# Attention rows: from a fold and a multiply on VectorE to scaled copies on ScalarE and adding transposes on TensorE

## The chip, the cores and the metric

The program runs on one core of one Trainium2 chip. The metric is the device time of one execution in microseconds; lower is better. A core has five engines that run their own instruction streams and wait for each other through semaphores: TensorE (PE, and PEld for its weight loads), VectorE (DVE), ScalarE (ACT), GpSimd (POOL) and SyncE (SP, here for DMA issues).

## The reference, cut to what matters

One layer of a streaming encoder over 2048 prompt tokens and 64 decode tokens (with 1024 cached keys). The part that the change touches is the sparse attention: 16 query heads in 4 groups of 4 share 4 key/value heads of width 64; each query attends to the 256 admissible keys that an indexer picks, with a relative-position bias.

```python
logits = jnp.einsum('bqhgd,bqkhd->bqhgk', qg, k_sel) * (HEAD_DIM ** -0.5)
...
logits = jnp.where(valid[:, :, None, None, :], logits + bias, -jnp.inf)
p = jax.nn.softmax(logits, axis=-1)
o = jnp.einsum('bqhgk,bqkhd->bqhgd', p, v_sel)
...
y_a = (o * jax.nn.silu(g_attn)) @ w_attn_out
```

The kernel doesn't gather keys: it takes the logits over all keys and adds a mask that leaves the picked ones.

## The kernel before, in words

The program is a chain of stages: front, gates and indexer, attention, branches, output. The change lies in `attention_stage` (lines 1556 to 1991) and its plan, `AttentionPlan` (from line 1446).

**Units.** A unit `u` is one group of heads `g` and one tile `t` of 128 queries; tile 16 is the decode tile of 64 queries. There are 4 x 17 = 68 units. Within a group the tiles are taken in the order 0, 15, 1, 14, ..., 7, 8, 16, a short one and a long one by turns: tile `t` has `t + 1` blocks of 128 keys.

**Steps.** A unit's key blocks are taken in pairs, and one pair is one step; 308 steps of pairs in all. In a step TensorE turns the blocks of pair `s` (line 1823), takes up to four chunks of scores for later units (lines 1807 and 1808) and multiplies pair `s - 2` with the values (line 1842). Each engine's loop over `plan.steps` is its order of work; nothing else orders it. Products are kept to fp32 accuracy by splitting numbers in a high part and a remainder. For the values this gives two halves: the matmuls of line 1842 leave, for every head, 64 rows from the high parts of the values and 64 rows from their remainders in one bank, `acc`.

**One step on the other engines.**
- VectorE: `masked` (line 1952) adds the mask or bias to each chunk of scores out of its bank and keeps a minimum; then the remainder of the turned blocks, `plo` (line 1986); then `rows` and `columns` where a unit ends.
- ScalarE: the cast of the turned blocks, `phi` (line 1912), which waits for TensorE's turning; the exponentials of units whose chunks are masked (line 1893), which also sum into `total`; then the copy of `acc` (line 1920) two steps behind a unit's last pair.
- GpSimd: splits queries and keys and prepares `near`, the bias of the last 256 keys (lines 1749, 1751, 1768, 1769).

**A unit's end.** With L its last pair: in step L+2 ScalarE copies `acc` to `accs` (line 1920). The next unit's first multiplication into `acc` waits for that copy. In step L+3 TensorE turns the four heads of `accs` to rows (line 1853, four transposes of 128x128); VectorE takes the reciprocal of `total` (line 1960), folds the two halves (line 1964, 512 columns of PSUM to 256) and multiplies by the reciprocal (line 1967). In step L+4 TensorE turns the 256 columns back (line 1862, two transposes), and VectorE multiplies by the gate (line 1975); SyncE stores the result.

**The ring.** Chunks of scores, `rows` and `columns` share three PSUM banks by turns. The n-th use of a bank waits until the use three places before has been read; before the change all readers are VectorE's, and one semaphore, `s_ring`, counts them:

```python
def ring_free(key):
    if plan.slot[key] >= plan.RING:
        pe.wait_ge(s_ring, plan.slot[key] - plan.RING + 1)
```

Of the kernel before, what the change touches and what calls it, by code (L numbers as in the profile page):

```python
# [25 lines left out]
P = 128  # L26
# [1419 lines left out]
class AttentionPlan:  # L1446
# [9 lines left out]
    def __init__(self):  # L1456
# [63 lines left out]
        self.slot = {}  # L1520
        for s in self.steps:
            for key in ([("max",) + x for x in self.chunks_at[s]] + [("rows", u) for u in self.rows_at[s]]
                        + [("cols", u) for u in self.cols_at[s]]):
                self.slot[key] = len(self.slot)
# [23 lines left out]
    def final(self, u, h):  # L1548

        return self.slot[("max", u, h, len(self.chunks(u)) - 1)]  # L1550
# [5 lines left out]
def attention_stage(nc, mem, x, out, scr):  # L1556
# [11 lines left out]
    with ExitStack() as ctx:  # L1568
# [10 lines left out]
                           + [([P, Q4], F32)] * 2 + [([P, GW], F32)] * 2  # L1579
# [21 lines left out]
        s_acc, s_ri, s_fold = sem("acc"), sem("ri"), sem("fold")  # L1601
# [13 lines left out]
        def _(sp):  # L1615
            def group(g):
# [5 lines left out]
                if g >= 2:  # L1622
                    end = NTL * (g - 1) - 1
                    sp.wait_ge(s_rp, plan.final(end, GROUP - 1) + 1)
                    sp.wait_ge(s_near, GROUP * (end + 1))
# [30 lines left out]
            def masks_of(u):  # L1656
                t = units[u][1]
                at, width = score_offset(t) // 2, keys_of(t)[1]
                if u >= 3:
                    sp.wait_ge(s_ring, plan.final(u - 3, GROUP - 1) + 1)  # L1660
                sp.dma_start(masks[u % 3][:, 0:width].bitcast(F32), scr["mk"][:, at:at + width // 2]).then_inc(s_mk[u % 3], 16)

            def gates(u):
                g, t = units[u]
                n = plan.queries(u)
                if u >= 3:
                    sp.wait_ge(s_ring, plan.slot[("cols", u - 3)] + 1)
# [3 lines left out]
            def store(u):  # L1671
                g, t = units[u]
                n = plan.queries(u)
                sp.wait_ge(s_ring, plan.slot[("cols", u)] + 1)
# [19 lines left out]
        def _(pool):  # L1694
# [50 lines left out]
            def queries(u):  # L1745
                pool.wait_ge(s_q[u % 2], 32 * (u // 2 + 1))
                if u >= 3:
                    pool.wait_ge(s_rp, plan.final(u - 3, GROUP - 1) + 1)
# [4 lines left out]
            def nears(u, piece=None):  # L1753
# [7 lines left out]
                for h in range(GROUP):  # L1761
# [3 lines left out]
                    if e >= 2:  # L1765
                        pool.wait_ge(s_ring, plan.final(u if h >= 2 else u - 1, (h + 2) % GROUP) + 1)
# [16 lines left out]
        def _(pe):  # L1783
            def ring_free(key):
                if plan.slot[key] >= plan.RING:
                    pe.wait_ge(s_ring, plan.slot[key] - plan.RING + 1)
# [69 lines left out]
            def columns(u):  # L1856
# [30 lines left out]
        def _(act):  # L1887
            def exps(u, h):
# [3 lines left out]
                act.wait_ge(s_ring, plan.final(u, h) + 1)  # L1892
# [11 lines left out]
            for s in plan.steps:  # L1904
# [18 lines left out]
        def _(dve):  # L1923
# [8 lines left out]
            def masked(u, h, c):  # L1932
# [16 lines left out]
                if c:  # L1949
                    dve.wait_ge(s_ring, plan.slot[("max", u, h, c - 1)] + 1)  # L1950
# [5 lines left out]
            def rows(u):  # L1956
                n = plan.queries(u)
                src = bank(("rows", u))[0:n, :].rearrange("p (h s d) -> p h d s", h=GROUP, s=2)
                mine = orow[u % 2][0:n, :].rearrange("p (h d) -> p h d", h=GROUP)
# [612 lines left out]
```

## Time and profile before

| | |
|---|---|
| Time, median of 3 runs | 3480.4 us (3471.67 to 3483.89) |
| The profiled execution | 3479.13 us, span 3477.5 us |
| Busy over the span | PE 94%, PEld 87%, DVE 77%, ACT 42%, POOL 30% |
| Attention stage | about 1860 to 2845 us from the start |
| Mean granted TensorE clock | 0.98 of full speed |

The profile is of one execution. Busy time counts an engine's instructions, not its waits; a matmul's duration is longer than the distance at which matmuls follow each other, because they are pipelined. The figures in brackets behind an instruction are its engine's idle time before it and what ended it.

### The profile page before, as it was taken

The numbers are of one execution on the slowest core, as the hardware profiler recorded it, in microseconds if no ns is written. First come the engines' busy times: TensorE is split into PE (matmuls) and PEld (weight loads), VectorE is DVE, ScalarE is ACT, GpSimd is POOL, SyncE is SP. The second block draws the span as 40 slices with busy tenths as digits, with TensorE's granted clock in tenths as the row PEclk, the third lists the DMA queues.
The fourth block names the chain that finished last, engine by engine and source line by source line (L and its number), as shares of the span: only waits on it lengthen the run. The fifth ranks groups of instructions, "written<-read, shape, count | busy, mean of one in ns | idle before, by whom it ended". The sixth has DMA issues, their size and how long they took to land. (4 is left out here: it accounts for less than half of the span.)

```text
span 3477.5 us, 50401 instructions
## 1 busy us (share of the span) xinstructions
PE 3268.8 (94%) x19461; PEld 3008.9 (87%) x19461; DVE 2691.2 (77%) x4071; ACT 1466.0 (42%) x1961; POOL 1037.6 (30%) x885
## 2 busy tenths in 40 slices
PE   6999999999999999999998999898999989999998
PEld 3889888999999899999996777777777779989987
DVE  2432788998989899999995888898898875886444
ACT  2312567988930100010004666676676650323121
POOL 2222111453335300000003443543533324664200
PEclk9999999999999999999999999999999999999999
DMA  7265534545555643344444322323221235667443
GB/s 262 76 181 161 150 118 130 165 148 191 174 187 183 250 151 145 141 170 156 166 147 109 91 56 65 80 56 86 57 61 52 58 112 179 202 210 267 136 145 112
DMA packets 381524, 485.53 MB, mean 140 GB/s; under 512 B 49296, under 2 KB 304464, under 8 KB 379685
## 3 DMA queue, kind: packets, MB, share of 16 engines
q1 hardware_dynamic: 324133, 288.19, 27.7%
q10 hardware_dynamic: 46960, 152.90, 12.5%
q0 software_dynamic: 10256, 42.23, 3.0%
q8 instruction: 95, 1.56, 0.2%
q14 instruction: 80, 0.66, 0.1%
HBM read 301.98 MB, written 184.13 MB: 140 GB/s over the span
## 5 line engine op out<-in xcount | busy, mean ns | idle before, releaser
L1126 PE MATMUL psum<-ha,gt 128*128 128x352 f32 x8136 | 1350.9, 324 | 5.1 <-DVE ha L1402 3.6
L1126 PEld LDWEIGHTS psum<-ha,gt 128*128 128x128 f32 x8136 | 1321.1, 188 | 8.7 <-DVE ha L1402 3.8
L1438 DVE SCALAR_TENSOR_TENSOR cv<-cv,vecs,cv 128x1056 f32<-128x1056 f32 (+1 forms) x480 | 607.7, 1346 | 0.0
L1912 ACT CAST at<-psum 128x1024 fp32r<-128x1024 f32 (+2 forms) x308 | 288.9, 938 | 318.8 <-PE psum L1823 318.5
L1986 DVE TENSOR_TENSOR at<-psum,at 128x1024 fp32r<-128x1024 f32 (+2 forms) x308 | 345.9, 1127 | 80.2 <-ACT at L1912 78.3
L1823 PE MATMUL psum<-ident,at 128*128 128x128 f32 (+1 forms) x2320 | 346.5, 276 | 39.8 <-ACT at L1893 30.3
L1842 PE MATMUL psum<-at,at 128*128 128x512 f32 (+1 forms) x1160 | 343.2, 399 | 27.3 <-ACT at L1920 26.8
L1823 PEld LDWEIGHTS psum<-ident,at 128*128 128x128 f32 (+1 forms) x2320 | 275.8, 143 | 102.3 <-ACT at L1893 37.7
L703 PE MATMUL psum<-br,br 128*128 128x352 f32 x2016 | 340.6, 330 | 14.9 <-DVE br L2359 10.7
L703 PEld LDWEIGHTS psum<-br,br 128*128 128x128 f32 x2016 | 334.0, 192 | 18.6 <-issue 12.0
L777 DVE TENSOR_SCALAR_CACHE_REDUCE gl<-gt,gl 128x1792 bf16<-128x1792 f32 (+8 forms) x263 | 337.7, 1350 | 1.2
L1257 ACT ACTIVATE gt<-psum 128x1056 f32<-128x1056 f32 x80 | 84.0, 1050 | 591.6 <-PE psum L1126 591.6
L1893 ACT ACTIVATE at<-at,at 128x2048 f32<-128x2048 f32 (+16 forms) x272 | 325.8, 1201 | 10.7 <-DVE at L1952 10.7
L748 ACT ACTIVATE gl<-gt,gl 128x2048 bf16<-128x2048 f32 (+6 forms) x224 | 314.0, 1404 | 16.3 <-DVE gl L793 12.5
L1807 PE MATMUL psum<-at,at 128*128 128x512 f32 (+5 forms) x688 | 294.1, 428 | 14.2 <-DVE at L1967 7.2
L1769 POOL TENSOR_TENSOR at<-at,at 128x256 f32<-128x256 f32 (+2 forms) x272 | 177.7, 657 | 425.9 <-DVE at L1952 425.1
L1097 POOL TENSOR_TENSOR gt<-gt,ones 128x1024 fp32r<-128x1024 f32 x60 | 123.1, 2052 | 602.5 <-PE psum L1126 602.5
L1952 DVE CUSTOM_DVE_ANT_0 at<-psum,at,at 128x512 f32<-128x512 f32 (+5 forms) x416 | 270.7, 675 | 29.7 <-PE psum L1808 25.0
L1842 PEld LDWEIGHTS psum<-at,at 128*128 128x128 f32 x1160 | 207.8, 192 | 70.7 <-issue 24.3
L1808 PE MATMUL psum<-at,at 128*128 128x512 f32 (+5 forms) x688 | 252.1, 367 | 0.0
L1380 DVE SCALAR_TENSOR_TENSOR gt<-gt,wi,gt 128x768 f32<-128x768 f32 (+10 forms) x168 | 187.3, 1124 | 44.6 <-ACT gt L1321 36.9
L1321 ACT ACTIVATE gt<-psum 128x640 f32<-128x640 f32 (+10 forms) x192 | 153.8, 802 | 102.2 <-PE psum L1181 84.1
(253 smaller groups left out, 4143.3 us busy)
## 6 DMA issues: line engine op xcount, KB each, us to landing
scratch_ws<-gt SPq DMA_DIRECT2D x112, 512.0 KB, 4.0
gt<-scratch_ws ACTq DMA_DIRECT2D x110, 512.0 KB, 5.0
gt<-in_w_in_dram SPq DMA_DIRECT2D x60, 512.0 KB, 5.8
scratch_gm<-gt ACTq DMA_DIRECT2D x32, 528.0 KB, 3.0
br<-scratch_gm ACTq DMA_DIRECT2D x32, 528.0 KB, 3.8
scratch_m<-br POOLq DMA_DIRECT2D x32, 528.0 KB, 5.1
at<-scratch_q SPq DMA_DIRECT2D x128, 128.0 KB, 2.9
scratch_u<-gl POOLq DMA_DIRECT2D x16, 528.0 KB, 4.2
```

Source lines behind the costliest of these rows:

```text
L703: last = self.nc.tensor.matmul(self.psum[b][:, j, 0:W // 3], w[b][:, c, :], a[:, c, j * (W // 3):(j + 1) * (W // 3)], start=(c == 0 and k ...
L748: nc.scalar.activation(junks[(done + k) % 2][:, 0:keys_of(t)[1]], part_of(scores, t), ACT.Sign, bias=cells["candidate"][:, j:j + 1].bitcas ...
L777: nc.vector.tensor_scalar(junks[k % 2][:, 0:keys_of(t)[1]], part_of(scores, t), threshold[:, j:j + 1].bitcast(F32), None, compare, ALU.add ...
L1126: return nc.tensor.matmul(of[:, j, 0:W // 3], part[:, c, :], a[:, c, j * (W // 3):(j + 1) * (W // 3)], start=(c == 0 and k == 0), stop=(c ...
L1438: ins = nc.vector.scalar_tensor_tensor(to[:, 0:width], mine[:, k_:k_ + width], tap, to[:, 0:width], ALU.mult, ALU.add)
L1807: nc.tensor.matmul(bank(key)[:, 0:w], qhi[u % 3][:, at:at + P], kst[g % 2][:, key0:key0 + w], start=True, stop=False)
L1823: last = nc.tensor.transpose(turned[j % 2][:, k, h * n:(h + 1) * n], row_of(u)[0:n, h, b * P:(b + 1) * P], mem.ident[0:n, 0:n])
L1842: last = nc.tensor.matmul(acc[:, 0:n], vst[g % 2][:, v, :], of[:, k, 0:n], start=(part == 0 and b == 0), stop=(part == 1 and b == plan.blo ...
L1893: nc.scalar.activation(mine, mine, ACT.Exp, bias=least[0:n, u % 3, h, c:c + 1], scale=-1.0, accum_out=total[0:n, u % plan.SUMS, h:h + 1]). ...
L1912: nc.scalar.copy(phi[j % 3][:, 0:len(mine), 0:n], turned[j % 2][:, 0:len(mine), 0:n]).then_inc(s_phi, 1)
L1952: nc.vector.tensor_tensor_reduce(out=row_of(u)[0:n, h, k:k + w], in0=bank(key)[0:n, 0:w], in1=other, scale=-1.0, scalar=least[0:n, u % 3, ...
L1986: nc.vector.tensor_tensor(plo[j % 3][:, 0:len(mine), 0:n], turned[j % 2][:, 0:len(mine), 0:n], phi[j % 3][:, 0:len(mine), 0:n].bitcast(F32 ...
```

## The change

- ScalarE takes over the reading of `rows`: four activations of 128x128 per unit (function Copy), one for each head, with that head's column of the reciprocal as scale, from the bank into `orow`. `orow` now holds both halves side by side (512 columns instead of 256). They stand in ScalarE's step L+3 behind the exponentials and ahead of the copy of `acc`.
- VectorE keeps the reciprocal alone in `rows`; the fold and the multiply go.
- TensorE's `columns` turns both halves and adds them in the bank: four matmuls with `is_transpose` per unit instead of two, the second of each pair with `start=False`.
- The ring's readers are now two engines, so the plan keeps for each use what was there before (`former`), VectorE's reads are counted without `rows` (`taken`), and ScalarE's in a semaphore of their own, `s_norm`, four per unit.

```diff
@@ AttentionPlan
+        self.slot, self.taken, self.former, keys = {}, {}, {}, []
...
+                if len(keys) >= self.RING:
+                    self.former[key] = keys[-self.RING]
+                self.slot[key] = len(keys)
+                keys.append(key)
+                if key[0] != "rows":
+                    self.taken[key] = len(self.taken)
@@ buffers
-                           + [([P, Q4], F32)] * 2 + [([P, GW], F32)] * 2
+                           + [([P, Q4], F32)] * 4
@@ tensor
             def ring_free(key):
-                if plan.slot[key] >= plan.RING:
-                    pe.wait_ge(s_ring, plan.slot[key] - plan.RING + 1)
+                former = plan.former.get(key)
+                if former is not None and former[0] == "rows":
+                    pe.wait_ge(s_norm, GROUP * (former[1] + 1))
+                elif former is not None:
+                    pe.wait_ge(s_ring, plan.taken[former] + 1)
...
                 ring_free(("cols", u))
-                pe.wait_ge(s_ring, plan.slot[("rows", u)] + 1)
+                pe.wait_ge(s_norm, GROUP * (u + 1))
                 for c in range(2):
-                    last = nc.tensor.transpose(bank(("cols", u))[:, c * n:(c + 1) * n], orow[u % 2][0:n, c * P:(c + 1) * P], mem.ident[0:n, 0:n])
+                    for part in range(2):
+                        last = nc.tensor.matmul(bank(("cols", u))[:, c * n:(c + 1) * n], orow[u % 2][0:n, part * GW + c * P:part * GW + (c + 1) * P], mem.ident[0:n, 0:n],
+                                                start=(part == 0), stop=(part == 1), is_transpose=True)
@@ scalar, behind the step's exponentials
+                for u in plan.rows_at[s]:
+                    n = plan.queries(u)
+                    act.wait_ge(s_ri, u + 1)
+                    act.wait_ge(s_rp, plan.slot[("rows", u)] + 1)
+                    if u >= 2:
+                        act.wait_ge(s_rp, plan.slot[("cols", u - 2)] + 1)
+                    mine = orow[u % 2][0:n, :].rearrange("p (s h d) -> p h s d", s=2, h=GROUP)
+                    for h in range(GROUP):
+                        nc.scalar.activation(mine[:, h], bank(("rows", u))[0:n, h * P:(h + 1) * P].rearrange("p (s d) -> p s d", s=2), ACT.Copy,
+                                             scale=rinv[0:n, u % 2, h:h + 1]).then_inc(s_norm, 1)
@@ vector, rows
+                if u >= 2:
+                    dve.wait_ge(s_norm, GROUP * (u - 1))
                 nc.vector.reciprocal(rinv[0:n, u % 2, :], total[0:n, u % plan.SUMS, :]).then_inc(s_ri, 1)
-                dve.wait_ge(s_rp, plan.slot[("rows", u)] + 1)
-                if u >= 2:
-                    dve.wait_ge(s_rp, plan.slot[("cols", u - 2)] + 1)
-                nc.vector.tensor_reduce(mine, src, axis=AX.X, op=ALU.add).then_inc(s_fold, 1)
-                dve.wait_ge(s_ri, u + 1)
-                dve.wait_ge(s_fold, u + 1)
-                nc.vector.tensor_tensor(mine, mine, rinv[0:n, u % 2, :].unsqueeze(2).to_broadcast([n, GROUP, HD]), ALU.mult).then_inc(s_ring, 1)
```

Elsewhere waits on `s_ring` count `plan.taken[...]` instead of `plan.slot[...]`, with the same meaning.

## Rows read from the trace of the kernel before

**Rows 1.** Windows, attention: us, busy PE, PEld, DVE, ACT, POOL, then PEclk, DMA.
```profile
1893.00:2845.00 952.00, 865.16 (x5162) 710.25 (x5161) 817.03 (x1901) 621.55 (x891) 380.27 (x526) 0.98 0.24 63
```

**Rows 2.** Waits there: who waited <- for whom: us, times, longest.
```profile
ACT at L1912 <- PE psum L1823: 317.8, 211, 5.2
...
DVE at L1986 <- ACT at L1912: 75.0, 52, 3.3
...
PE psum L1823 <- ACT at L1893: 28.0, 16, 2.8
PE psum L1842 <- ACT at L1920: 26.8, 23, 2.9
...
PEld psum L1862 <- DVE at L1967: 13.5, 21, 1.7
...
PEld psum L1807 <- DVE at L1967: 10.9, 18, 1.4
PE psum L1823 <- DVE at L1986: 9.0, 19, 0.8
```

**Rows 3.** Line 1967 (min/median/max ns), and its group (us, mean ns).
```profile
L1967 DVE TENSOR_TENSOR at<-at,at x68: 418/426/2384, 1893.3 to 2840.3; 128x256 f32<-128x256 f32 x64, 64x256 f32<-64x256 f32 x4
...
L1967 DVE TENSOR_TENSOR at<-at,at 128x256 f32<-128x256 f32 x64 | 36.3, 567 | 6.7
```

**Rows 4.** ScalarE's groups by form: busy us, mean ns; last, line 2134, min/median/max ns.
```profile
L1920 ACT COPY at<-psum 128x512 f32<-128x512 f32 x64 | 37.1, 579 | 7.8 <-PE psum L1842 7.6
...
L364 ACT ACTIVATE fr<-fr,rstd 128x1024 f32<-128x1024 f32 x17 | 19.4, 1147 | 26.4 <-DVE rstd L445 26.4
...
L1920 ACT COPY at<-psum 128x256 f32<-128x256 f32 x4 | 1.5, 376 | 1.1 <-PE psum L1842 1.1
...
L1896 ACT ACT_TABLE_LOAD x1 | 1.3, 1283 | 4.0 <-PEq L136 4.0
...
L2134 ACT ACTIVATE bn<-psum,bn x6: 554/556/559, 3002.1 to 3148.7; 128x352 f32<-128x352 f32 x6
```

**Rows 5.** Timeline at the rows of one unit of tile 5: start, us, what.
```profile
2284.93 0.60 PE L1853 MATMUL psum<-ident,at 128*128 128x128 f32 x4
...
2285.86 0.17 DVE L1960 RECIPROCAL at<-at 128x4 f32<-128x4 f32 x1
...
2286.71 0.43 DVE L1967 TENSOR_TENSOR at<-at,at 128x256 f32<-128x256 f32 x1
...
2286.90 1.02 ACT L1912 CAST at<-psum 128x1024 fp32r<-128x1024 f32 x1 [1.18 <-PE psum L1823]
...
2287.87 0.38 PE L1862 MATMUL psum<-ident,at 128*128 128x128 f32 x2
...
2288.09 0.60 PE L1823 MATMUL psum<-ident,at 128*128 128x128 f32 x4
```

**Rows 6.** Timeline at the rows of one unit of tile 9.
```profile
2087.62 0.19 ACT L1893 ACTIVATION_READ_ACCUMULATOR at<-at,at 128x1 f32 x1
...
2087.71 1.00 ACT L1912 CAST at<-psum 128x1024 fp32r<-128x1024 f32 x1
2087.83 0.19 PEld L1807 LDWEIGHTS psum<-at,at 128*128 128x128 f32 x1 [0.39 <-DVE at L1967]
```

**Rows 7.** Timeline where the decode unit is followed by tile 0.
```profile
2128.07 0.59 ACT L1920 COPY at<-psum 128x512 f32<-128x512 f32 x1
...
2129.34 0.16 DVE L1960 RECIPROCAL at<-at 64x4 f32<-64x4 f32 x1
...
2129.44 1.09 PE L1842 MATMUL psum<-at,at 128*128 128x512 f32 x4
...
2131.19 0.30 PE L1853 MATMUL psum<-ident,at 128*128 128x128 f32 x1 [0.66 <-DVE at L1967]
```

**Rows 8.** Timeline where tile 15 is followed by tile 1.
```profile
2159.42 0.17 DVE L1960 RECIPROCAL at<-at 128x4 f32<-128x4 f32 x1
...
2160.34 1.09 PE L1842 MATMUL psum<-at,at 128*128 128x512 f32 x4
```

More of the change, by code:

```diff
@@ L1518, in __init__ @@
         self.group_at = {self.last[per * (g - 1) + 3] if g else self.begin: g for g in range(KV)}
-        self.slot = {}
+        self.slot, self.taken, self.former, keys = {}, {}, {}, []
         for s in self.steps:
@@ L1548, in final @@
     def final(self, u, h):
-        return self.slot[("max", u, h, len(self.chunks(u)) - 1)]
+        return ("max", u, h, len(self.chunks(u)) - 1)
     def pair(self, s):
@@ L1600, in attention_stage @@
         s_rp, s_ring, s_pad, s_exp, s_turn, s_phi, s_plo, s_pv = (sem(n) for n in ("rp", "ring", "pad", "exp", "turn", "phi", "plo", "pv"))
-        s_acc, s_ri, s_fold = sem("acc"), sem("ri"), sem("fold")
+        s_acc, s_ri, s_norm = sem("acc"), sem("ri"), sem("norm")
         SET = 3
@@ L1623, in group @@
                     end = NTL * (g - 1) - 1
-                    sp.wait_ge(s_rp, plan.final(end, GROUP - 1) + 1)
+                    sp.wait_ge(s_rp, plan.slot[plan.final(end, GROUP - 1)] + 1)
                     sp.wait_ge(s_near, GROUP * (end + 1))
@@ L1659, in masks_of @@
                 if u >= 3:
-                    sp.wait_ge(s_ring, plan.final(u - 3, GROUP - 1) + 1)
+                    sp.wait_ge(s_ring, plan.taken[plan.final(u - 3, GROUP - 1)] + 1)
                 sp.dma_start(masks[u % 3][:, 0:width].bitcast(F32), scr["mk"][:, at:at + width // 2]).then_inc(s_mk[u % 3], 16)
@@ L1666, in gates @@
                 if u >= 3:
-                    sp.wait_ge(s_ring, plan.slot[("cols", u - 3)] + 1)
+                    sp.wait_ge(s_ring, plan.taken[("cols", u - 3)] + 1)
                 sp.dma_start(ga[u % 3][:, :, 0:n],
@@ L1673, in store @@
                 n = plan.queries(u)
-                sp.wait_ge(s_ring, plan.slot[("cols", u)] + 1)
+                sp.wait_ge(s_ring, plan.taken[("cols", u)] + 1)
                 sp.dma_start(scr["a"][g * GW:(g + 1) * GW, t * P:t * P + n].rearrange("(c p) t -> p c t", p=P),
@@ L1747, in queries @@
                 if u >= 3:
-                    pool.wait_ge(s_rp, plan.final(u - 3, GROUP - 1) + 1)
+                    pool.wait_ge(s_rp, plan.slot[plan.final(u - 3, GROUP - 1)] + 1)
                 nc.gpsimd.tensor_copy(qhi[u % 3][:], qraw[u % 2][:]).then_inc(s_query, 1)
@@ L1765, in nears @@
                     if e >= 2:
-                        pool.wait_ge(s_ring, plan.final(u if h >= 2 else u - 1, (h + 2) % GROUP) + 1)
+                        pool.wait_ge(s_ring, plan.taken[plan.final(u if h >= 2 else u - 1, (h + 2) % GROUP)] + 1)
                     if width > n and h < 2:
@@ L1891, in exps @@
                 mine = row_of(u)[0:n, h, 0:width]
-                act.wait_ge(s_ring, plan.final(u, h) + 1)
+                act.wait_ge(s_ring, plan.taken[plan.final(u, h)] + 1)
                 nc.scalar.activation(mine, mine, ACT.Exp, bias=least[0:n, u % 3, h, c:c + 1], scale=-1.0,
@@ L1949, in masked @@
                 if c:
-                    dve.wait_ge(s_ring, plan.slot[("max", u, h, c - 1)] + 1)
+                    dve.wait_ge(s_ring, plan.taken[("max", u, h, c - 1)] + 1)
                 dve.wait_ge(s_rp, plan.slot[key] + 1)
```

3 lines of the change are left out of this document (removed).

## The prediction

> **What bounds the kernel now.** I read the page's busy table first: TensorE is busy 94% of the span, so what counts is TensorE's time. The diff touches the attention stage alone, so next come the windows of that stage: of 952 us TensorE is busy 865 and VectorE 817, while ScalarE has 622, a third of it free [rows 1]. The reader is to see two things: TensorE has only 87 us to give back, and VectorE, from which work is taken, is the second busiest, not the first. Then the waits of that stage. ScalarE's idle time is nearly all waiting for the turned blocks [rows 2]; TensorE's own idle splits into ScalarE's exponentials and the copy of the output sum (28.0 and 26.8 us), the remainder of the turned blocks (9.0), and the multiply of line 1967, for which the weight loads stood 13.5 + 10.9 = 24.4 us [rows 2]. That last one is the only wait that the change aims at directly. Last, the timeline around single units, because these waits depend on order more than on totals.
>
> **Removed.** VectorE's fold and multiply: from the end of the reciprocal (2285.86 + 0.17 = 2286.03) to the end of the multiply (2286.71 + 0.43 = 2287.14) is 1.11 us [rows 5]. The multiply has a median of 0.426 us but a mean of 0.567 and a longest of 2.384 [rows 3], so 68 x 0.14 = 9.6 us more are delays of single ones. Together 68 x 1.11 + 9.6 = 85 us off VectorE, 817 to about 732.
>
> **Added to TensorE.** Two more turning matmuls of 128 columns in each of 68 units, 136 in all. Their price is the pitch in the stream, not the duration of one. Two of line 1862 start at 2287.87 and the next group at 2288.09, 0.22 us for two, 0.11 each [rows 5]; 136 x 0.11 = **+15 us**. Nothing covers it: TensorE is the busiest engine, and these stand in its queue ahead of the next step's blocks. The second of each pair adds into the bank instead of overwriting; no row shows a turning matmul that adds. From below I take 0.11, as reading and writing the same columns can't be cheaper than writing them; from above the whole duration of one, 0.38 - 0.11 = 0.27 us, which would make 37. I take 0.11, since line 1842's adding matmuls run in groups of four in 1.09 us [rows 7] without such a gap.
> By the Trainium skill (TensorE: Matmul & The Clock Gate, Part 4: PE-mode transpose) a 128x128 transpose took about 275 ns in one kernel's context; priced so, the 136 would be an estimated 37 us and the sum below +40. The trace has about that duration but less than half of it as pitch, and the pitch decides here.
>
> **Added to ScalarE.** Four operations a unit, each 128x128 out of PSUM, scaled from a column. From the copies of 512 and 256 columns, (579 - 376) / 256 = 0.79 ns a column and a fixed 173 ns [rows 4]. Line 2134 reads PSUM too, with a column as operand, and needs 556 ns for 352 columns where the line gives 452: 104 ns for the column [rows 4]. So one is 173 + 101 + 104 = 378 ns. Successive operations overlap by 0.10 us (the read at 2087.62 ends at 2087.81, the next starts at 2087.71) [rows 6], so four take 0.38 + 3 x 0.28 = 1.2 us. Bounds: without the column's 0.10 it is 0.27 + 3 x 0.17 = 0.8; with no overlap 4 x 0.38 = 1.5. Over 68 units 82 us, ScalarE 622 to 704: by its total it has room. What counts is where they stand in its queue: behind the step's exponentials, ahead of the copy of another unit's sum and of the next step's turned blocks.
>
> **Moved: the release of the bank.** Before, the slot came free 1.11 us after the reciprocal. Now ScalarE waits for that same reciprocal, which still stands behind VectorE's remainders, then needs 0.06 + 1.2: 1.26 us. So the slot is not freed earlier, but 0.15 later; at 2287.29 instead of 2287.14 [rows 5]. TensorE was waiting in about 30 units (39 waits, some of both kinds): +4. Two exceptions. Where the multiply was held up, ScalarE's version is not; of the 9.6 us about 7 stood on TensorE's path: -7. And where ScalarE is still busy with exponentials (tiles 8 to 10, eight units) the slot comes late: they end at 2087.81, the slot would be free at 2089.0, and TensorE was ready at 2087.83 - 0.39 = 2087.44; it waits 1.6 instead of 0.4 [rows 6]. About +1 each: +8. Together **+5 us**.
>
> **Queued behind the new wait.** The next cast of turned blocks (line 1912) starts at 2286.90 now and at 2287.3 then [rows 5]; over all units I estimate 0.8 us of delay on average, 55 us in all. I cost it at nothing: the cast's products are multiplied two steps later, VectorE is free for its remainder 1.1 us sooner, and ScalarE falls idle again before the next cast (211 such waits [rows 2]). Without that cover it would be up to 55. The copy of the sum (line 1920) has no such cover where the next unit has a single pair: it then stands in the same step behind the four operations. Ahead of tile 0 it ends at 2128.66 now; with the reciprocal ending at 2129.50 it would end at 2129.50 + 1.26 + 0.58 = 2131.34, and TensorE multiplies at 2129.44: 1.9 us late, of which 0.66 is a wait that stands there anyway [rows 7]. Where tile 1 follows tile 15 the reciprocal ends at 2159.59, the copy would end at 2161.43, TensorE multiplies at 2160.34: 1.1 us [rows 8]. Three of the first kind and four of the second: 3 x 1.3 + 4 x 1.0 = **+8 us**.
>
> **What VectorE's relief gives.** Just behind these seven places a second unit's reciprocal no longer stands behind a fold and multiply; 0.6 us each: **-4 us**. Elsewhere VectorE caused TensorE at most the 9.0 us at line 1823 [rows 2], some more at the bank slots. But its own idle time is mostly waiting for ScalarE's casts (75.0 us [rows 2]), and where VectorE is ahead already its relief buys nothing. I take **-6 us**, between 0 and -15.
>
> **The sum.** 15 + 5 + 8 - 4 - 6 = +18 us. The profiled execution took 3479.1 us (span 3477.5), 1.3 below the median of 3480.4. 3479.1 + 18 = **3497 us**. A measurement can tell about 0.3%, 10.4 us.
>
> **Rivals.**
> A, forecast: TensorE pays the transposes and the slots come no earlier. Its own range, with the four operations between 1.0 and 1.35 us: 3488 to 3511. Chance 0.50.
> B, the other side: the reciprocal comes earlier. If VectorE, 85 us lighter, runs ahead of the remainders so that the reciprocal is done when the rows arrive, the slot is free 1.2 us after them and most of the 24.4 us goes, with it VectorE's 9: 15 - 24 - 9 + 4 = -14, 3465 us. It decides from where the reciprocal ends on average 0.5 us earlier against the rows than now (it ends 0.50 after them, at 2286.03 against 2285.53 [rows 5]). For it: VectorE at 86% is a queue that one can expect to shorten everywhere. Against: it waits for ScalarE in between, and that resets it. Chance 0.15.
> C, even: a burst of 0.8 to 1.0 us turns the +5 into about -6 and the +8 into 6, and the relief reaches 10: 15 - 6 + 6 - 4 - 10 = +1, 3480 us. For it: ScalarE's fixed part is the least known. Chance 0.22.
> D, ScalarE becomes the hold-up: a burst of 1.5 makes the +5 into 22 and the +8 into 10, relief 3: 15 + 22 + 10 - 4 - 3 = +40, 3519 us. The same result comes if the adding transposes cost 0.27. Chance 0.10.
> E, each change between exponential and scaled copy loads a table: 1.283 us twice in 68 units [rows 4] is 174 us more on ScalarE ahead of the casts and copies; if about 100 of them reach TensorE, beside the 18, it is 3479 + 18 + 100 = 3597 us. Against: line 364 scales by a column with the same function between squares and square roots, 17 times in 1147 ns [rows 4], without a load of its own. Chance 0.03.
>
> **How the numbers follow.** The time is A's, 3497. The range takes in C and D and leaves out most of B and E: 3470 to 3521. Slower by over 0.3% (above 3490.8): most of A, D and E, 0.55. Within 0.3%: C and the low end of A, 0.28. Faster: B and a little of C, 0.17.
>
> **What would show it.** In the profile after: TensorE's busy time in the stage up by 10 to 20 us; groups of four at the columns with 0.43 us to the next group (right) or over 0.6 (wrong, toward D). ScalarE's four operations in 1.2 us, their first starting at the reciprocal's end rather than at the rows' end. Waits of the casts' followers: TensorE's waits for the copy at line 1920 up from 26.8 us by about 8, and waits for the scaled copies of some 25 to 30 us where those for line 1967 stood. VectorE's busy time down by 80 to 90 us with little of it seen in the span. I am wrong if the first of the four operations waits for the rows instead of the reciprocal in most units (B), or if table loads stand between them (E).

## The result and the profile after

The changed kernel took 3494.6 us (median of 9 runs, 3493.2 to 3507.9) against 3478.7 for the kernel before (9 runs, 3469.6 to 3485.5): a ratio of 1.0059, 95% interval 1.0042 to 1.0075, or some 16 us slower. The forecast was 3497, slower, and its range 3470 to 3521; the time lies 2.4 us below the forecast and inside the range. But two of the forecast's terms missed their sizes, one carried the wrong sign and one cost was put at nothing; these errors cancel nearly in full.

The profiled execution after took 3507.9 us, 13 above its own median. Its attention stage starts at 1888.3 us instead of 1879.9. Nothing in the code ahead of it changed, and in a second profile of the same kernel the stage starts at 1878.8 (granted clock 0.979 for the whole, 0.976 in the first). So these 8.4 us are no part of the change; they go with the lower clock of that execution. Inside the stage, from the first group of turned blocks to the last, it is 957.1 us before, 977.9 after, and 977.8 in the second profile: **+21 us**, and this repeats. First the windows of exactly that stage, as in [rows 1], after:

```profile
1888.30:2866.20 977.90, 885.51 (x5341) 731.78 (x5339) 761.81 (x1783) 700.24 (x1174) 385.28 (x536) 0.98 0.24 63
```

and before, over the same stretch (the window of [rows 1] is a little shorter):

```profile
1879.90:2837.00 957.10, 873.27 (x5207) 717.19 (x5205) 823.73 (x1917) 630.58 (x906) 386.45 (x536) 0.98 0.24 64
```

TensorE has 12.2 us more work, VectorE 62 less and ScalarE 70 more. TensorE's idle time (length less busy) went from 83.8 to 92.4 us. So of the 21 us some 12 are work and some 9 are waiting: VectorE's relief bought next to nothing. The waits say where it went (who waited, for whom, us, times, longest). Over the whole stage before, which is longer than the window of [rows 2]:

```profile
DVE at L1986 <- ACT at L1912: 78.0, 54, 3.3
...
DVE at L1952 <- PE psum L1808: 35.8, 83, 3.4
PE psum L1823 <- ACT at L1893: 30.3, 17, 2.8
...
PEld psum L1862 <- DVE at L1967: 11.9, 20, 1.7
...
PE psum L1807 <- DVE at L1967: 7.2, 11, 1.0
...
PE psum L1862 <- DVE at L1967: 4.9, 9, 1.3
...
PE psum L1853 <- DVE at L1967: 0.7, 1, 0.7
```

and over the whole stage after:

```profile
ACT at L1922 <- PE psum L1831: 201.0, 156, 3.0
...
DVE at L1999 <- ACT at L1922: 107.8, 85, 3.5
DVE at L1972 <- PE psum L1816: 91.5, 187, 4.0
ACT at L1933 <- DVE at L1980: 67.5, 50, 3.5
...
PE psum L1850 <- ACT at L1940: 34.4, 32, 2.9
PE psum L1831 <- ACT at L1903: 34.1, 20, 2.8
...
PEld psum L1815 <- ACT at L1933: 11.6, 14, 1.5
PEld psum L1871 <- ACT at L1933: 7.8, 15, 1.2
PE psum L1831 <- DVE at L1999: 7.7, 18, 0.8
PE psum L1815 <- ACT at L1933: 7.4, 10, 1.0
...
PE psum L1871 <- ACT at L1933: 4.0, 8, 0.8
```

Line numbers have moved: TensorE's 1807 and 1808 are 1815 and 1816, 1823 is 1831, 1842 is 1850, 1853 is 1861, 1862 is 1871; ScalarE's 1893, 1912 and 1920 are 1903, 1922 and 1940; VectorE's 1952, 1960 and 1986 are 1972, 1980 and 1999; 1967 is replaced by ScalarE's copies at 1933. So:
- the copy of the sum cost TensorE 26.8 us [rows 2] and costs 34.4, +7.6;
- the exponentials cost it 30.3 and cost 34.1, +3.8;
- the remainders cost it 9.0 [rows 2] and cost 7.7, -1.3;
- the matmuls' waits for the reader of the output rows were 7.2 + 4.9 + 0.7 = 12.8 and are 7.4 + 4.0 = 11.4, -1.4; the weight loads' waits for it were 24.4 with the last units and are 21.0 with them: smaller, not larger;
- VectorE now waits 107.8 us for the casts (78.0 before) and 91.5 us for the score products at line 1972 (35.8 before). That is where its 62 us went: into waiting for ScalarE and TensorE;
- ScalarE has a new wait: 67.5 us for the reciprocal of line 1980.

The four differences of TensorE's matmuls add up to +8.7 us, beside the 8.6 by which its idle time grew.

The unit of [rows 5], after:

```profile
2300.47 0.60 PE L1861 MATMUL psum<-ident,at 128*128 128x128 f32 x4
...
2301.41 0.17 DVE L1980 RECIPROCAL at<-at 128x4 f32<-128x4 f32 x1
...
2301.61 1.15 ACT L1933 ACTIVATE at<-psum,at 128x128 f32<-128x128 f32 x4 [0.34 <-DVE at L1980]
...
2302.64 1.03 ACT L1922 CAST at<-psum 128x1024 fp32r<-128x1024 f32 x1
...
2303.40 0.60 PE L1871 MATMUL psum<-ident,at 128*128 128x128 f32 x4
...
2303.83 0.60 PE L1831 MATMUL psum<-ident,at 128*128 128x128 f32 x4
```

The rows end at 2301.07, the reciprocal at 2301.58, the four copies at 2302.76: 1.69 us behind the rows, where it was 2287.14 - 2285.53 = 1.61 in [rows 5]. The four turning matmuls at the columns take 2303.83 - 2303.40 = 0.43 us to the next group, 0.11 each as forecast. Over all 68 units I took the distance from the end of the rows to the end of the last instruction that reads them or divides them, called the **release** from here on: 2.06 us on average before, 2.04 after. The average hides two opposite moves. In units without a hold-up it goes from 1.62 to 1.70 us. In three units of tile 4, where the multiply had been held up, it goes from 3.09, 3.58 and 3.64 to 1.71, 1.70 and 2.24; and in eight units of tiles 8, 9 and 10, where exponentials now stand ahead of the copies, it grows by 0.3 to 1.1 us. In 54 of the 68 units the first copy starts within 0.04 us of the reciprocal's end. A unit like the ones of [rows 6], after:

```profile
2097.96 0.19 ACT L1903 ACTIVATION_READ_ACCUMULATOR at<-at,at 128x1 f32 x1
2098.05 1.13 ACT L1933 ACTIVATE at<-psum,at 128x128 f32<-128x128 f32 x4
...
2099.23 0.19 PEld L1815 LDWEIGHTS psum<-at,at 128*128 128x128 f32 x1 [1.46 <-ACT at L1933]
```

Here exponentials hold ScalarE, and TensorE's weight load waits 1.46 us where it waited 0.39. And the place of [rows 8], where the copy of the sum is queued behind the four:

```profile
2173.49 0.17 DVE L1980 RECIPROCAL at<-at 128x4 f32<-128x4 f32 x1
...
2173.69 1.15 ACT L1933 ACTIVATE at<-psum,at 128x128 f32<-128x128 f32 x4 [1.38 <-DVE at L1980]
...
2174.71 0.60 ACT L1940 COPY at<-psum 128x512 f32<-128x512 f32 x1
...
2175.46 0.93 PE L1850 MATMUL psum<-at,at 128*128 128x512 f32 x3 [0.91 <-ACT at L1940]
```

ScalarE stood idle for 1.38 us ahead of the four. The sum that the copy behind them reads was complete for most of that time:

```profile
2171.45 1.09 PE L1850 MATMUL psum<-at,at 128*128 128x512 f32 x4
```

It ended at 2172.54, the copy began at 2174.71, and TensorE then waited 0.91 us for it.

### The profile page after: what moved, and what is told of

Its sections match the earlier page's. It is cut to its first block and busy times, and to the rows that moved or that the text cites. A ratio compares the mean times of both kernels' runs of the same rounds, so it can differ in the third digit from the quotient of the medians.

```text
span 3506.2 us, 50743 instructions
## 1 busy us (share of the span) xinstructions
PE 3287.4 (94%) x19597; PEld 3029.9 (86%) x19597; DVE 2624.1 (75%) x3935; ACT 1538.1 (44%) x2233; POOL 1036.9 (30%) x885
## 3 DMA queue, kind: packets, MB, share of 16 engines
q1 hardware_dynamic: 324133, 288.19, 27.7%
## 5 line engine op out<-in xcount | busy, mean ns | idle before, releaser
L1999 DVE TENSOR_TENSOR at<-psum,at 128x1024 fp32r<-128x1024 f32 (+2 forms) x308 | 346.3, 1128 | 109.7 <-ACT at L1922 107.8
L1831 PE MATMUL psum<-ident,at 128*128 128x128 f32 (+1 forms) x2320 | 347.0, 276 | 42.5 <-ACT at L1903 34.1
L1850 PE MATMUL psum<-at,at 128*128 128x512 f32 (+1 forms) x1160 | 341.6, 397 | 34.9 <-ACT at L1940 34.4
L1903 ACT ACTIVATE at<-at,at 128x2048 f32<-128x2048 f32 (+16 forms) x272 | 327.5, 1210 | 11.2 <-DVE at L1972 11.2
```

The source lines that it names most:

```text
L1831: last = nc.tensor.transpose(turned[j % 2][:, k, h * n:(h + 1) * n], row_of(u)[0:n, h, b * P:(b + 1) * P], mem.ident[0:n, 0:n])
L1850: last = nc.tensor.matmul(acc[:, 0:n], vst[g % 2][:, v, :], of[:, k, 0:n], start=(part == 0 and b == 0), stop=(part == 1 and b == plan.blo ...
L1903: nc.scalar.activation(mine, mine, ACT.Exp, bias=least[0:n, u % 3, h, c:c + 1], scale=-1.0, accum_out=total[0:n, u % plan.SUMS, h:h + 1]). ...
L1999: nc.vector.tensor_tensor(plo[j % 3][:, 0:len(mine), 0:n], turned[j % 2][:, 0:len(mine), 0:n], phi[j % 3][:, 0:len(mine), 0:n].bitcast(F32 ...
```

## The experiments

**How they are compared.** The time of a run hangs on TensorE's granted clock too: over all runs, each kernel with its own level, a run is 2.5 us shorter for every 0.001 of mean granted clock more. The column "at one clock" is the mean time of a kernel less that of the kernel before (100 runs), both brought to the same clock with that slope; what is left then scatters by 1.6 to 3.4 us (standard deviation) from run to run, so that the standard error of a kernel's mean is 0.5 to 1 us and that of a difference of two kernels about 1 us. It is a regression, not a measurement of its own. The runs come from several chips; beside the runs of before from its own chip a kernel's figure moves by up to 1 us. The ratio is of the raw times. "Stage" and "idle" (TensorE's, length less busy) are from one profile each, whose clocks differ. Names beginning with b are built on the kernel before, the others on the changed one.

| kernel | ratio to before, 95% | at one clock, us | stage, us | idle, us | release, us |
|---|---|---|---|---|---|
| before | 1 | 0 | 957.1 | 83.8 | 2.06 |
| changed (ratio of 9 runs, at one clock of 15) | 1.0059 [1.0042, 1.0075] | +18.8 | 977.9 | 92.4 | 2.04 |
| changed, again | 1.0042 [1.0027, 1.0057] | | 977.8 | 91.5 | 2.02 |
| b_double_turn | 1.0025 [1.0011, 1.0039] | +7.7 | 969.0 | 83.1 | 2.09 |
| a_no_add | 1.0031 [1.0013, 1.0050] | +7.0 | 975.3 | 92.9 | 2.00 |
| a_copy_first | 1.0033 [1.0019, 1.0046] | +13.6 | 971.1 | 87.9 | 2.05 |
| a_early_recip | 1.0002 [0.9989, 1.0015] | +2.0 | 958.1 | 81.6 | 1.49 |
| a_early_copy | 0.9995 [0.9983, 1.0007] | -0.5 | 959.8 | 77.7 | 1.50 |
| a_one_copy | 0.9990 [0.9979, 1.0001] | -1.0 | 960.0 | 78.6 | 1.50 |
| b_fold_matmul | 1.0017 [1.0004, 1.0030] | +5.8 | 967.1 | 72.0 | 0.95 |
| b_early_recip | 0.9992 [0.9981, 1.0003] | -2.7 | 957.8 | 84.0 | 2.02 |
| b_no_multiply | 0.9954 [0.9938, 0.9971] | -20.5 | 940.7 | 73.8 | 1.36 |
| v_scale | 0.9970 [0.9955, 0.9985] | -10.2 | 950.0 | 72.1 | 1.32 |
| b_free_at_fold | 0.9977 [0.9963, 0.9992] | -5.5 | 955.9 | 82.8 | 2.11 |

**What two more turning matmuls a unit cost: b_double_turn.** The kernel before, with each column block turned twice.

```
                 for c in range(2):
-                    last = nc.tensor.transpose(bank(("cols", u))[:, c * n:(c + 1) * n], ...)
+                    for part in range(2):
+                        last = nc.tensor.transpose(bank(("cols", u))[:, c * n:(c + 1) * n], ...)
```

> The kernel before, with each of its two column transposes (line 1862) issued twice into the same columns: TensorE's extra work of the change alone, with VectorE's fold and multiply left as they were. Own theory (these stand in TensorE's stream and nothing covers them, 0.11 us each): 136 x 0.11 = +15 us, ratio 1.0043 against before, attention stage (first turned block to last, 957.1 us before) about 972. Rival (they fall into TensorE's idle time at a unit's end, and the change's whole loss is ScalarE's queue): within 4 us, ratio under 1.0012.

It measured +7.7 us at one clock, half of the 15 of the pitch; its stage is 11.9 longer, its TensorE 12.6 busier.

**The same from the other side: a_no_add.** The changed kernel, without the second of each pair.

```
-                    for part in range(2):
+                    for part in range(1):
-                        ... start=(part == 0), stop=(part == 1), is_transpose=True)
+                        ... start=True, stop=True, is_transpose=True)
```

> The changed kernel without the second transposes: only the halves from the high parts are turned back, the halves from the remainders are left out of the result. Own theory: 15 us below the changed kernel, so the time of before within 0.2% (ratio 0.999 to 1.003), stage about 963. Rival (all the loss is ScalarE's queue): still 1.005 to 1.006, stage about 977.

It is 18.8 - 7.0 = 11.8 us below the changed kernel at one clock. The raw times say less, 3488.6: in its profiled execution the granted clock of the stage is lower:

```profile
1880.10:2855.40 975.30, 882.38 (x5206) 726.80 (x5204) 759.36 (x1783) 698.73 (x1174) 385.12 (x536) 0.97 0.24 63
```

and its runs spread from a mean clock of 0.973 to 0.985. Why, is open. Its stage is only 2.6 us shorter than the changed kernel's, at that lower clock. The two kernels bracket the price: 8 to 12 us, 0.06 to 0.09 a matmul. Why it is less than 0.11 isn't shown: if these matmuls ran in time that was idle before, the idle time should be less, and in b_double_turn it is less by only 0.7 us.

**The copy of the sum ahead of the scaled copies: a_copy_first.**

```
                 for u, h in plan.exps_at[s]:
                     exps(u, h)
+                for u in plan.copy_at[s]:
+                    ... nc.scalar.copy(accs[u % 2][:, 0:n], acc[:, 0:n]).then_inc(s_acc, 1)
                 for u in plan.rows_at[s]:
                     ... the four scaled copies
-                for u in plan.copy_at[s]:
-                    ...
```

> The changed kernel with ScalarE's copy of the sum issued ahead of the four scaled copies where both stand in one step (seven places). Own theory: the +8 us that were put on these seven places come back, ratio about 1.0035 to 1.004, stage about 970; TensorE's waits for the copy fall from 34.4 to about 27 us. Rival (what is lost at those places is lost anyway, by the bank or the next cast): under 2 us, stage 976 or more.

5.2 us came back at one clock, 6.8 in the stage; the forecast term was 8. The wait of the values' matmuls shows it directly: 34.4 us in the changed kernel, 27.7 here (line 1930 is the copy), 26.8 in [rows 2].

```profile
PE psum L1831 <- ACT at L1903: 34.0, 20, 2.8
PE psum L1850 <- ACT at L1930: 27.7, 24, 2.9
```

The wait for the exponentials stays at 34, so this order is not its cause.

**The reciprocal ahead of the remainders and maxima: a_early_recip.**

```
                 j = plan.pair(s)
+                for u in plan.rows_at[s]:
+                    rows(u)
                 for item in plan.chunks_at[s]:
                 ...
-                for u in plan.rows_at[s]:
-                    rows(u)
```

> The changed kernel with VectorE's reciprocal issued at the start of its step instead of behind the chunks and the remainder of that step. Own theory (the release of the bank waits for the reciprocal in most units, 0.7 us behind the rows on average): ScalarE's first scaled copy starts 0.1 us behind the rows in some 55 of 68 units, the banks come free at about +1.3 us instead of +2.04, waits of TensorE for the scaled copies fall from 11 to under 4 us and those for the copy of the sum fall by 4 to 7; 10 to 15 us below the changed kernel, ratio 1.001 to 1.003, stage 963 to 968. Rival (ScalarE's queue is set by the casts and exponentials, not by the reciprocal): unchanged, ratio 1.005 to 1.006.

This is the experiment that settles most: one instruction moved in VectorE's queue gives 18.8 - 2.0 = 16.8 us. The reciprocal now ends 2.4 us ahead of the rows' end, and the release falls from 2.04 to 1.49. What ScalarE waits for before the four copies has changed:

```profile
L1933 ACT ACTIVATE at<-psum,at x272: 348/367/418, 1884.0 to 2834.2; 128x128 f32<-128x128 f32 x128, 64x128 f32<-64x128 f32 x8
its engine sat idle before it (us, times) until:
  issue: 21.4, 18
  PE psum L1861: 18.5, 19
who waited for it (us, times):
  PEld psum L1815: 6.5, 7
  PEld psum L1871: 4.7, 5
```

No wait for the reciprocal is left (it was 67.5 us), and the weight loads' waits are 11.2 instead of 21.0. TensorE's waits for the copy of the sum fall too, from 34.4 to 29.2, and those for the exponentials from 34.1 to 32.0. What remains of the release is ScalarE's own: its first copy starts 0.35 us behind the rows, and the four take 1.14. The 16.8 us are not a cost that the change brought in: its release, 2.04, was no worse than the 2.06 of before. They are what the move to ScalarE could have given and didn't, and here they pay for the added transposes and the longer queue.

**Both orders: a_early_copy.** The two edits above together.

```
+                for u in plan.copy_at[s]:
+                    ... nc.scalar.copy(accs[u % 2][:, 0:n], acc[:, 0:n]).then_inc(s_acc, 1)
                 for u in plan.rows_at[s]:
                     ... the four scaled copies
...
                 j = plan.pair(s)
+                for u in plan.rows_at[s]:
+                    rows(u)
```

> The changed kernel with both reorderings: reciprocal at the start of VectorE's step, copy of the sum ahead of the scaled copies. The early reciprocal alone took the time back to that of before (ratio 1.0002), the copy first gave part (1.0033). Own theory (two separate waits, which add): a further 4 to 7 us, ratio 0.998 to 0.999, stage 951 to 955 at the same clock. Rival (with the reciprocal early the copy is no longer late, so nothing is left for the second): ratio 1.000, stage 957 to 959.

-0.5 us at one clock, 2.5 below a_early_recip: less than the 4 to 7 expected, and not far above the scatter. TensorE's wait for the copy of the sum falls only from 29.2 to 27.4 us. With the reciprocal early the copy no longer stands behind an idle ScalarE, so little is left for the second edit.

**One copy for four: a_one_copy.**

```
-                    for h in range(GROUP):
-                        nc.scalar.activation(mine[:, h], bank(("rows", u))[0:n, h * P:(h + 1) * P]...,
-                                             ACT.Copy, scale=rinv[0:n, u % 2, h:h + 1]).then_inc(s_norm, 1)
+                    nc.scalar.copy(orow[u % 2][0:n, :], bank(("rows", u))[0:n, :]).then_inc(s_norm, GROUP)
```

> The changed kernel with one copy of 512 columns instead of four scaled ones; the division by the sum of the exponentials is left out. The wait for the reciprocal stays. It asks what the length of the burst is worth: 0.58 us instead of 1.14. Own theory (release and copy of the sum 0.55 us earlier everywhere): 8 to 12 us below the changed kernel, ratio 1.0025 to 1.004, stage 966 to 970. Rival (what counts is when the burst begins, not how long it is): under 4 us, stage 974 or more.

A gain of 19.8 us, twice the 8 to 12 that I had put on it: the burst of 1.14 us becomes one copy of 0.59, and the release falls by 0.54. Over 68 units that is 37 us, of which about half shows in the time: the length of ScalarE's burst costs at least as much per microsecond as the reciprocal's lateness (16.8 us for 0.55).

**Another way to do without the fold: b_fold_matmul.** TensorE adds the halves as it turns the rows, by a plain matmul with a matrix that adds them.

```
-                    last = nc.tensor.transpose(bank(("rows", u))[0:n, h * P:(h + 1) * P], accs[u % 2][...], mem.ident[:])
+                    last = nc.tensor.matmul(bank(("rows", u))[0:n, h * HD:(h + 1) * HD], accs[u % 2][...], mem.fold[:], start=True, stop=True)
...
-                nc.vector.tensor_reduce(mine, src, axis=AX.X, op=ALU.add).then_inc(s_fold, 1)
-                nc.vector.tensor_tensor(mine, mine, rinv..., ALU.mult).then_inc(s_ring, 1)
+                nc.vector.tensor_tensor(mine, src, rinv..., ALU.mult).then_inc(s_ring, 1)
```

> The kernel before with the fold moved to TensorE without additional instructions: the four transposes of line 1853 become four matmuls with a stationary accs and a moving 128x64 matrix of two stacked identities, so that the halves are added while the rows are made; VectorE takes the reciprocal and one multiply of 256 columns out of PSUM. The fold (0.66 us) goes from VectorE and nothing is added to ScalarE. If these matmuls cost no more than the transposes: the bank is free 0.6 us earlier, of the 24.4 us of weight-load waits for line 1967 10 to 15 us go, ratio 0.995 to 0.998. Rival (an fp32 matmul takes several passes where a transpose takes one, so the four cost up to 0.4 us more than the 0.43 us of the transposes): 68 x 0.4 = +27 us less the 10 to 15, ratio 1.003 to 1.006.

+5.8 us. In its timeline each of the four matmuls stands as two instructions (x8):

```profile
2292.51 1.00 PE L1853 MATMUL psum<-fold,at 128*128 128x64 f32 x8
...
2293.35 0.61 PE L1823 MATMUL psum<-ident,at 128*128 128x128 f32 x4
```

0.84 us to the next group, where four turning matmuls of twice the columns take 0.43: 0.41 more, 28 us over 68 units. The release is the shortest of all, 0.95 us, and would give 28 - 5.8 = 22 back. The profile puts less on both sides: TensorE is 21.8 us busier in the stage and 11.8 less idle. So the release gave 12 to 22 us. By column that is 0.84 / 256 against 0.43 / 512, a factor of 3.9. The Trainium skill (TensorE: Matmul & The Clock Gate, Terms) calls the transpose mode four times faster for FP32, and this trace agrees with its 3.9.

**The changed kernel again: a_again.**

> The changed kernel itself, beside the others on one chip: ratio 1.005 to 1.006 and a stage of 976 to 980 us if the slow stretches of the clock are as long in it as in its first profile (37.5 us).

1.0042, inside the first interval; its stage has the same 977.8 us. TensorE's waits in it are 35.1 us for the copy and 34.0 for the exponentials.

**The reciprocal early, in the kernel before: b_early_recip.** The reciprocal leaves its place ahead of the fold and the multiply and goes ahead of the step's maxima and remainders.

```
             def rows(u):
-                nc.vector.reciprocal(rinv[0:n, u % 2, :], total[0:n, u % plan.SUMS, :]).then_inc(s_ri, 1)
...
                 j = plan.pair(s)
+                for u in plan.rows_at[s]:
+                    n = plan.queries(u)
+                    nc.vector.reciprocal(rinv[0:n, u % 2, :], total[0:n, u % plan.SUMS, :]).then_inc(s_ri, 1)
```

> The kernel before with only the reciprocal moved to the start of VectorE's step; fold and multiply stay. A control for the early reciprocal of the changed kernel, which brought 17 us at equal clock. Own theory (what counts is when the bank of the rows comes free, about 30 us of time for each us of release; here it comes free only 0.17 to 0.26 us earlier): 5 to 8 us, ratio 0.9977 to 0.9986. Rival (the early reciprocal helps by its own place in VectorE's order, whatever reads the rows): 15 us or more, ratio under 0.996.

-2.7 us at one clock, and a ratio of 0.9992 whose interval holds 1: at most a small gain, less than the 5 to 8 us expected and far from the 15 of the rival. There, fold and multiply stand behind the remainders on the same engine with or without the reciprocal; the release is 2.02. The lateness was VectorE's; the reader on ScalarE gained 16.8 us from the earlier number, the reader on VectorE next to nothing.

**How much the release is worth: b_no_multiply.** The kernel before, with the division left out and the fold freeing the bank.

```
-                nc.vector.tensor_reduce(mine, src, axis=AX.X, op=ALU.add).then_inc(s_fold, 1)
-                dve.wait_ge(s_ri, u + 1)
-                dve.wait_ge(s_fold, u + 1)
-                nc.vector.tensor_tensor(mine, mine, rinv..., ALU.mult).then_inc(s_ring, 1)
+                nc.vector.tensor_reduce(mine, src, axis=AX.X, op=ALU.add).then_inc(s_ring, 1)
```

> The kernel before without the multiply of line 1967: the division by the sum of the exponentials is left out, the fold stays. The bank comes free 0.5 to 0.65 us earlier, and the multiply's long ones (up to 2.4 us) are gone. Own theory (release of the bank is the lever on VectorE as well): 15 to 20 us below before, ratio 0.994 to 0.996, waits of TensorE's weight loads for the rows' reader from 24.4 us to under 8. Rival (TensorE's stream hides most of it): under 6 us, ratio over 0.998.

-20.5 us at one clock for a release that is 0.70 us shorter; of the weight loads' 22.8 us of waits over the stage 2.8 are left. With it come the early reciprocal (16.8 us for 0.55), the single copy (19.8 for 0.54) and the plain matmul (12 to 22 for 1.11): 29 to 37 us per microsecond of release in the first three, 11 to 20 in the last, where next to no wait for the rows' reader is left to remove. This is no price of the release alone. Each of these kernels changes something else too: the waits for the copy of the sum fall with it on ScalarE, and VectorE has 32 us less to do here.

**The adding transposes with VectorE as the only reader: v_scale.** The changed kernel without ScalarE's copies: the reciprocal early, then one multiply that reads the four heads and both halves from the bank.

```
+                nc.vector.tensor_tensor(orow[u % 2][0:n, :].rearrange("p (s h d) -> p h s d", s=2, h=GROUP),
+                                        bank(("rows", u))[0:n, :].rearrange("p (h s d) -> p h s d", h=GROUP, s=2),
+                                        rinv[0:n, u % 2, :].unsqueeze(2).unsqueeze(3).to_broadcast([n, GROUP, 2, HD]), ALU.mult).then_inc(s_norm, GROUP)
```

> The changed kernel with the scaling on VectorE again: early reciprocal, then one multiply of the 512 columns out of PSUM by the reciprocal (an estimated 0.69 us, as line 1986 takes for 512 columns), both halves kept and added by TensorE's four column transposes. ScalarE's queue is as in the kernel before. Own theory: the bank comes free at about +1.3 us instead of 2.06, worth some 24 us, less the 10 to 12 us of the adding transposes: 12 us below before, ratio 0.996 to 0.998. Rival (VectorE's order was not the hold-up, ScalarE's relief is not either, and the transposes are the whole price): ratio 1.002 to 1.003.

0.9970 [0.9955, 0.9985]: this beats both kernels, by 10 and by some 29 us at one clock. Its multiply:

```profile
L1978 DVE TENSOR_TENSOR at<-psum,at x68: 670/681/692, 1888.7 to 2828.4; 128x512 f32<-128x512 f32 x64, 64x512 f32<-64x512 f32 x4
```

0.68 us in one instruction, never over 0.69, for a fold of 0.66 plus the multiply of [rows 3], which ran up to 2.38. Its release is 1.32 us. Against b_no_multiply, with about the same release, it is 10.3 us slower, which is a third figure for the 136 transposes (VectorE is 4 us busier too, and the two come from one chip).

**Is it the bank or the columns' input: b_free_at_fold.** The kernel before with the reciprocal early and the bank released by the fold, while the columns still wait for the multiply.

```
                 if former is not None and former[0] == "rows":
-                    pe.wait_ge(s_norm, GROUP * (former[1] + 1))
+                    pe.wait_ge(s_fold, former[1] + 1)
```

Fold and multiply are as in the kernel before, and there are no second transposes; each engine's order is otherwise v_scale's.

> A version made from what the runs show. The work is that of the kernel before (fold and multiply on VectorE, two column transposes, nothing added to ScalarE), with the changed kernel's bookkeeping of the ring: the bank of the rows counts as read once the fold is done, only the columns wait for the multiply, and the reciprocal stands at the start of VectorE's step. Own theory (about 30 us of time for each us by which the bank comes free earlier): bank free at about +1.35 us instead of 2.06, columns' input at about +1.8 to 2.0; 12 to 20 us below before, ratio 0.994 to 0.9965, stage 940 to 948, below v_scale (0.997), which pays the adding transposes. Rival (the columns' wait for the multiply, 13.5 of the 24.4 us, is what matters, and the ring's is not): 2 to 6 us, ratio 0.998 to 0.9995.

-5.5 us, 0.9977: not the 12 to 20 us expected, but the rival's 2 to 6. The fold ends 1.41 us behind the rows and the multiply at 2.11. The bank comes free 0.65 us earlier than before, and that alone gives 5.5 - 2.7 = 2.8 us over b_early_recip (0.8 if each is held against the runs of before from its own chip), where 30 us per microsecond would have given 20. TensorE's idle time is 82.8 us, as before. The waits that stay are at the columns:

```profile
PEld psum L1871 <- issue: 11.7, 20, 1.7
```

"issue" means that the profile shows nothing it waited for; but in the kernel before the same wait stands there 20 times, 11.9 us in all and 1.7 at the longest, for the multiply. With it come 6.5 us of the matmuls there for line 1980, the multiply. So the bank alone is worth little. That the columns' input must come early as well, as it does in b_no_multiply and v_scale, fits this and is not isolated: both also take some 30 us off VectorE.

## Why the prediction was right, and where its terms were not

**The mechanism held.** ScalarE waits for the reciprocal that still stands behind VectorE's remainders, then needs four operations, so the slot is not freed earlier. Release 2.06 and 2.04 us, where the forecast had it later. It decided the case: as soon as the reciprocal is moved as well (a_early_recip), 16.8 us are gained, and the kernel is even with the one before. Rival B described that condition, the reciprocal ending 0.5 us earlier against the rows, but not its price: B's sum, in which a +4 stands without a source, gives 14 us below before, and the kernel with the early reciprocal is 2 above. By itself VectorE did not run ahead (it ends 0.69 us behind the rows on average, 0.74 before), because its time went into waits for others.

**Adding transposes, +15: mis-sized.** The pitch of 0.11 us and the group of four in 0.43 are right, and adding into the bank costs nothing beside overwriting: in b_double_turn the four that overwrite take 0.43 to 0.47 us to the next group. But 8 (doubled), 10 (v_scale) and 12 us (left out) were paid. The term was about a third too high; what covered the rest is not shown.

**Burst of 1.2 us: right, a little high.** 1.14 to 1.15; one operation of 128 columns 369 ns against 378. The Trainium skill (ScalarE: Activation LUTs, What ACT_TABLE_LOAD costs) gives 186 ns + 0.833 ns a column, 93 for a pointer operand and 93 of overlap; that makes an estimated 386 for one and 1.27 for four. Here the source is PSUM, and the trace's 369 ns and 1.15 us are below both; the measurement decides.

**Release of the bank, +5: wrong in sign.** The weight loads' waits fell from 24.4 to 21.0 us, and the matmuls' own from 12.8 to 11.4. The unit of [rows 6] behaves as forecast (1.46 us of wait against 1.6), and eight units of tiles 8 to 10 do have a later release; the held-up multiplies left, as forecast. What was too high is the general part: 0.15 us later in 30 units, where undisturbed units are 0.08 later. Which of the other two parts, -7 and +8, was off isn't shown.

**Copy of the sum behind the copies, +8: right.** +7.6 in the waits, 5 to 7 by the experiment a_copy_first; at the place of [rows 8] TensorE waits 0.91 us where 1.1 was forecast.

**Casts delayed, costed at nothing: missed.** TensorE's wait for the exponentials rose by 3.8 us and VectorE's for the casts from 78.0 to 107.8. Over the whole stage TensorE's is 30.3 to 32.3 us in the profiles of the seven kernels whose ScalarE doesn't copy the rows, 31.1 on average; in the five in which it does and waits for the late reciprocal 33.6 to 34.1, 34.0 on average; with the reciprocal early 32.0 in both. So some 3 us hang on ScalarE's copies, most of it on the wait ahead of them, though no run isolates this. The casts' slack of two steps, which the prediction named as the cover, didn't cover what is queued behind them: VectorE's remainders and ScalarE's next exponentials.

**VectorE's relief, -6 and -4: mis-sized.** TensorE's wait at the remainders went from 9.0 to 7.7 us: 1.3. The -4 behind the seven places was not isolated, and no wait shows it. The two removed groups do sum to 83 us of single durations (44.2 and 38.6), near the 85, but they overlapped their neighbours in the queue, and the engine's busy time, in which overlaps count once, fell by 62.

**The sum that the runs give:** about 10 for the transposes, 6 for the copy of the sum, 4 for the exponentials, -3 at the weight loads, -1 at the remainders: +16, beside the measured +16 and the 18.8 at one clock. The profile of the stage gives the same from its own side: 12.2 us of work, 7.6 for the copy of the sum, 3.8 for the exponentials, -1.4 at the rows' reader and -1.3 at the remainders, +20.9 of the 20.8 measured there. So the forecast of +18 was close partly by luck: against its 15, 5, 8, 0 and -10 the terms are off by -5, -8, -2, +4 and +9, and that nearly cancels.

**Rivals C and D** needed a burst of 0.8 to 1.0 and of 1.5 us; it is 1.15. **E:** the 272 operations run in 348 to 419 ns, and no table is loaded among them.

**Open:** why a_no_add runs at a lower mean clock; what the added transposes' missing third ran under; and how much of b_no_multiply's 20.5 us, and of v_scale's 10, is the earlier release and how much the 32 and 27 us that VectorE has less to do. Two engines reading one half each of the rows' bank was not tried.

## What to carry to other kernels

Work moved from a busy engine to a freer one is worth what it does to the moment at which the next engine is let go, not what it takes off the busy one: here 62 us off VectorE were worth about 1, and one reciprocal moved up in the queue was worth 17 in the changed kernel, and at most 3 in the kernel before, whose reader stands in that same queue. Ask what the first moved instruction waits for; if that still comes from the old engine's queue, move it first. Then ask what stands behind the new wait in the new engine's queue, and whether one longer instruction (0.68 us) can take the place of four short ones (1.15 us) or of two that depend on each other.

## What the runs showed of the hardware

- Four scaled copies of 128 columns from PSUM take 1.15 us on ScalarE, one copy of 512 columns 0.59 and one multiply of 512 columns on VectorE 0.68.
- A turning matmul that adds into the bank has the pitch of one that overwrites, 0.11 us. A plain fp32 matmul of 64 columns runs as two instructions, 0.21 us for both.
- A multiply of 256 columns between two SBUF tiles, 0.43 us at the median, took up to 2.4 us in the kernel before and 2.5 in b_free_at_fold; the one that reads 512 columns from PSUM (v_scale) never took over 0.69, and one of 256 columns from PSUM (b_fold_matmul) never over 0.43.
- A run is 2.5 us shorter, of 3480, for each 0.001 of mean granted clock more; the 12 executions of a_no_add lay between 0.973 and 0.985. This is a slope over runs, and no run sets the clock by itself.
